# A hybrid decoder layer on one core: the gated layer's input split before its norm is known

## The chip, the cores and the metric

The kernel runs on one core of a Trainium2 chip. The metric is the time of one execution on the device in microseconds (us). The engines are named as the profile names them: PE (TensorE), DVE (VectorE), ACT (ScalarE), POOL (GpSimd) and SP (SyncE, which issues the transfers).

## The reference, cut to what matters

```python
def rmsnorm(x, g):
    y = x * rsqrt(mean(x * x, axis=-1, keepdims=True) + EPS)
    return y * g

x  = x + W_out [RMSNorm_A(oA) | RMSNorm_B(oB)]                 # 1024 x 1024, gives x1
h2 = rmsnorm(x, norm_ffn_g)
gate = causal_dwconv(h2 @ w_gate, ffn_conv_w) + ffn_conv_b     # 3 taps along the sequence
x  = x + (silu(gate) * (h2 @ w_up)) @ w_down                   # D_FF = 2816
return rmsnorm(x, norm_final_g)
```

There are 1024 tokens and 1024 channels, everything in float32. Everything ahead of the first line (the input projection, the attention heads, the short convolution) is the same in both kernels.

## The kernel before, in words

**Layout.** Activations lie transposed: channels on the 128 partitions, the 1024 tokens along the free dimension. So `F1[:, X1 + d, :]` is the d-th block of 128 channels of x1, and 1/rms, which differs from token to token, is the same on all partitions and differs along the row.

**Products.** Every float32 product is made of three of a narrower type: both sides are split into a high part (a copy, ACT) and a low part (the value less the high part, DVE or POOL), and PE adds high*high, high*low and low*high. A "unit" is a block of weights of 128 x 1024. `load` (SP) brings it into `raw`, `split_hi` (ACT, line 304) and `split_lo` (DVE, line 311) make `wh` and `wl`, in a ring of three slots: a slot is free again when PE has done the unit three before it. `unit_tile` multiplies one 128 x 128 block of a unit with one block of channels, in six matmuls of 512 columns (lines 319, 320, 323); a unit is eight such tiles and leaves a 128 x 1024 result in a pair of PSUM banks. Each unit counts up `unit_done`.

**The end of the mixing half.** The output projection is eight units, OUT0 to OUT0 + 7. For each, `residual` on DVE adds the result to x1 (line 861), ACT squares it (`residual_square`, line 603), and DVE adds the square to `ACC` (line 867). The last square stays by itself.

**The norm.** `norm_sums` (line 240) lets PE sum the squares over the partitions, once for `ACC`, once for the last square. `norm_dve` makes 1/rms from the sums with a few small instructions (lines 263 to 283) and writes it into a diagonal matrix in `RB` (line 271); ACT has the square root in between (line 255). `norm_spread` (line 249) multiplies that matrix with ones, which gives 1/rms on all partitions, in PSUM pair 3.

**The gated layer.** DVE makes the eight blocks of h2 from x1, the norm's weight and pair 3 (line 879), ACT makes the high parts (line 614), DVE the even low parts (line 290) and POOL the odd ones (line 460). `two_units` multiplies the first gate unit and the first up unit tile by tile as the blocks come. From there PE takes pairs of feature blocks: gate, up, gate, up, and then `down`, two units of `w_down` for the pair before. `gated` on ACT and DVE works on one feature block f, whose place in its pair is e: ACT scales the gate's result and adds the bias (line 621), DVE adds two shifted taps (lines 889, 892), ACT takes silu (line 627), DVE multiplies with the up result (line 897), ACT and DVE split the product (lines 631, 899). `add_down` (line 909) adds the eight results of `down` to x1. The orders are written out by hand, each engine runs its list in order, and semaphores tie them.

Of the kernel before, what the change touches and what calls it, by code (L numbers as in the profile page):

```python
# [27 lines left out]
ALU = mybir.AluOpType  # L28
ACT = mybir.ActivationFunctionType
# [86 lines left out]
def hybrid_layer(nc, xT, w_units, w_cmp1, w_cmp2, params_d, consts_d, masks_d, alibi_q, alibi_k, outT):  # L116
    with ExitStack() as ctx:
# [3 lines left out]
        def sem(name):  # L121
            return ctx.enter_context(nc.semaphore(name))
# [65 lines left out]
        def f32(ap):  # L188
            return ap.bitcast(F32)
# [34 lines left out]
                                                       sem("ma_hi"), sem("ma_lo"))  # L224
        x1_ready, x1sq_ready, acc1_ready = sem("x1_ready"), sem("x1sq_ready"), sem("acc1_ready")
        g_tap, taps_ready, silu_ready, a_ready, a_hi, a_lo = (sem("g_tap"), sem("taps_ready"), sem("silu_ready"),
                                                              sem("a_ready"), sem("a_hi"), sem("a_lo"))
# [120 lines left out]
        m_lo = lambda k: R1[:, 4 + k, :] if k < 4 else R2[:, k, :]  # L348

        OT_PAIRS = [(OUT0 + 2) % 3, 3] * 2  # L350

# [14 lines left out]
        T1 = [F1[:, 0, :], F1[:, 1, :]]  # L366
        SA = [F1[:, 2, :], F1[:, 3, :]]
        ACC = F1[:, 4, :]
        SQ = [F1[:, 13, :], F1[:, 14, :]]
# [53 lines left out]
        def _(pool):  # L423
# [33 lines left out]
            nc.gpsimd.memset(ACC, 0.0).then_inc(acc_clear, 1)  # L457
            for k in range(1, KT, 2):
                pool.wait_ge(h_hi_ready, k + 1)
                nc.gpsimd.tensor_tensor(h_lo(k), F1[:, k % 4, :], f32(h_hi(k)), ALU.subtract).then_inc(h_lo_ready, 1)  # L460
            nc.gpsimd.memset(ACC, 0.0).then_inc(acc_clear, 1)

        @block.scalar
        def _(act):
# [130 lines left out]

            def residual_square(base, coef, i, k):
                split_hi(act, base + 2, coef, i, k)
                _, _, n = at(base, coef, i, k)
                d = n - OUT0
                act.wait_ge(x1_ready, d + 1)  # L600
                if not isinstance(d, int) or d:
                    act.wait_ge(acc1_ready, d)
                nc.scalar.activation(SQ[0], F1[:, bass.ds(X1 + d, 1), :].rearrange("p o t -> p (o t)"), ACT.Square)\
                    .then_inc(x1sq_ready, 1)

            residual_square(OUT0, 0, 0, 0)
            with act.Fori(0, 2) as i:
                for k in range(3):
                    residual_square(OUT0 + 1, 3, i, k)
            residual_square(OUT0 + 7, 0, 0, 0)  # L610
            norm_act(act, 2)
            for k in range(KT):
                act.wait_ge(h_ready, k + 1)
                nc.scalar.activation(h_hi(k), F1[:, k % 4, :], ACT.Copy).then_inc(h_hi_ready, 1)

            def gated(base, coef, i, k, e, f, par_pair, down):

                _, _, n = at(base, coef, i, k)
                split_hi(act, base + 2, coef, i, k)
                act.wait_ge(unit_done, n + 1)  # L620
                nc.scalar.activation(T1[e], pair(2 * e), ACT.Identity, scale=par(P_FCW + 3 * f + 2), bias=par(P_FCB + f))\  # L621
                    .then_inc(g_tap, 1)
# [27 lines left out]
        def _(dve):  # L650
# [203 lines left out]

            def residual(base, coef, i, k, summed=True):
                split_lo(dve, base + 2, coef, i, k)
                _, _, n = at(base, coef, i, k)
                d = n - OUT0
                dve.wait_ge(unit_done, n + 1)
                x1 = F1[:, bass.ds(X1 + d, 1), :].rearrange("p o t -> p (o t)")  # L860
                nc.vector.tensor_tensor(x1, pair((base + k) % 3), x1, ALU.add).then_inc(x1_ready, 1)
                if not summed:
                    return
                dve.wait_ge(x1sq_ready, d + 1)
                if not isinstance(d, int) or d:
                    dve.wait_ge(acc1_ready, d)
                nc.vector.tensor_tensor(ACC, ACC, SQ[0], ALU.add).then_inc(acc1_ready, 1)

            residual(OUT0, 0, 0, 0)
            with dve.Fori(0, 2) as i:  # L870
                for k in range(3):
                    residual(OUT0 + 1, 3, i, k)
            residual(OUT0 + 7, 0, 0, 0, summed=False)
            norm_dve(dve, steps, 2, D, 2)
            dve.wait_ge(rb_ready, 3)
            for k in range(KT):
                if k > 3 and k % 2:
                    dve.wait_ge(h_lo_ready, k // 2 - 1)
                nc.vector.scalar_tensor_tensor(F1[:, k % 4, :], F1[:, X1 + k, :], par(P_GFFN + k), pair(3),
                                               ALU.mult, ALU.mult).then_inc(h_ready, 1)  # L880
                if k % 2:
                    even_lo(dve, k - 1, 0, F1[:, (k - 1) % 4, :])

            def gated(base, coef, i, k, e, f, par_pair):
                _, _, n = at(base, coef, i, k)
                split_lo(dve, base + 2, coef, i, k)
                dve.wait_ge(g_tap, f + 1)
                gate = pair(2 * e)
                steps.add(nc.vector.scalar_tensor_tensor(T1[e][:, 1:], gate[:, 0:T - 1], par(P_FCW + 3 * f + 1),  # L889
# [5 lines left out]
                dve.wait_ge(unit_done, n + 2)  # L895
                dve.wait_ge(silu_ready, f + 1)
                nc.vector.tensor_tensor(SA[e], SA[e], pair(2 * e + 1), ALU.mult).then_inc(a_ready, 1)  # L897
# [42 lines left out]
        def _(pe):  # L940
# [226 lines left out]
            pe.wait_ge(acc1_ready, N_OUT - 1)  # L1167
            norm_sums(ACC, 8, whole=False)
            pe.wait_ge(x1sq_ready, N_OUT)
            norm_sums(SQ[0])  # L1170
            norm_spread(pe, 2)
            pe.wait_ge(x1_ready, N_OUT)
            two_units(pe, FFN0, 0)
            for k in (2, 3):
                unit_matmuls(pe, FFN0, 0, 0, k, k, h_hi, h_lo)

# [28 lines left out]
            with pe.Fori(0, 5) as i:  # L1205
                for s in range(2):
                    base = FFN0 + 4 + 6 * s
                    f = 4 * i + 2 * s + 2
                    for k in range(4):
                        if k % 2 == 0:  # L1210
                            pe.wait_ge(a_ready, f - 2 + k // 2 + 1)
                        unit_matmuls(pe, base, 12, i, k, k, h_hi, h_lo)
                    pe.wait_ge(a_lo, f)
# [113 lines left out]
```

## Time and profile before

| | |
|---|---|
| median of 3 runs | 1520.31 us (1517.73 to 1522.61) |
| the profiled execution | 1520.41 us, of which the profile's span is 1518.7 us |
| PE busy | 1449.0 us (95%) |
| DVE, ACT, POOL busy | 719.8, 446.1, 65.9 us |
| mean granted TensorE clock | 0.967 |
| products by unit (lines 319, 320, 323), PE busy | 470.6 + 469.0 + 371.1 us |

Busy time is summed over the span, and since PE works on several matmuls at once, a busy PE is not PE at its peak. The chain of work that ended last has PE for 88% of the span, DVE for 5%, and time in which nothing that the profile shows was waited for ("issue") for 3%. The granted clock is a share of 2.4 GHz: 1.00 is the upper of the two levels, 0.50 the lower (1.2 GHz), and a value between is a mean over a stretch that has both.

### The profile page before, as it was taken

What the parts mean: (1) busy time and instruction counts of PE and PEld (TensorE: products, weight loads), DVE (VectorE), ACT (ScalarE), POOL (GpSimd) and SP (SyncE); (2) the same over time, 40 slices, a digit from 0 to 9 for tenths busy, and PEclk for the clock granted to TensorE, in tenths of its full rate; (3) what the DMA queues carried; (4) which work ended last, traced back from release to release, by engine and by line L of the source; (5) the groups of instructions that cost most, each with busy time, mean ns of one, the idle gap of its engine ahead of it and who ended that gap; (6) DMA issues with size and microseconds to landing.
All of it is one profiled execution on the core that took longest, in us unless ns stands there. A gap on an engine that the chain in (4) does not pass through costs nothing.

```text
span 1518.7 us, 17439 instructions
## 1 busy us (share of the span) xinstructions
PE 1449.0 (95%) x6656; PEld 1149.8 (76%) x6670; DVE 719.8 (47%) x882; ACT 446.1 (29%) x625; POOL 65.9 (4%) x56
## 2 busy tenths in 40 slices
PE   7999999999897998989989999999999999999995
PEld 6788888876565765668868888888888888888874
DVE  6433512496564955653353434344343434434356
ACT  5211101405776047842132111212112121111211
POOL 0010000001110001110020000000000000000000
PEclk9999999799997999999989999999999999999997
DMA  5111120000000030012102110211111111110102
GB/s 207 55 62 42 56 97 0 9 1 3 1 1 6 1 114 0 1 56 70 42 14 69 42 56 28 65 45 46 50 41 55 55 42 44 53 49 34 55 0 110
DMA packets 18686, 67.62 MB, mean 45 GB/s; under 512 B 2088, under 2 KB 2856, under 8 KB 18472
## 3 DMA queue, kind: packets, MB, share of 16 engines
q1 hardware_dynamic: 18396, 66.03, 12.9%
q0 software_dynamic: 240, 0.93, 0.4%
q8 instruction: 32, 0.52, 0.2%
q14 instruction: 18, 0.15, 0.0%
HBM read 63.01 MB, written 4.19 MB: 44 GB/s over the span
## 4 chain that ended last, share of the span: by engine, by line
PE 88%; DVE 5%; issue 3%; POOL 2%; ACT 1%; DMA 1%; DVEq 0%; SPq 0%; ACTq 0%; POOLq 0%
PE PS L319 18%; PE PS L320 18%; PE PS L323 18%; PE PS L1195 5%; PE PS L1199 5%; PE PS L1196 5%; PE PS L1021 3%; PE PS L1022 2%; PE PS L1117 2%; PE PS L1118 2%; PE PS L1119 1%; PE PS L1098 1%; PE PS L1099 1%; DVE nmax L774 1%; PE PS L1003 1%
## 5 line engine op out<-in xcount | busy, mean ns | idle before, releaser
L319 PE MATMUL PS<-R,wh 128*128 128x512 f32 x1200 | 470.6, 392 | 17.0 <-DVE wl L311 11.3
L320 PE MATMUL PS<-R,wh 128*128 128x512 f32 x1200 | 469.0, 391 | 0.0
L323 PE MATMUL PS<-R,wl 128*128 128x512 f32 x1200 | 371.1, 391 | 0.0
L319 PEld LDWEIGHTS PS<-R,wh 128*128 128x128 f32 x1200 | 226.5, 189 | 66.5 <-DVE wl L311 11.7
L320 PEld LDWEIGHTS PS<-R,wh 128*128 128x128 f32 x1200 | 226.6, 189 | 47.5 <-issue 0.5
L323 PEld LDWEIGHTS PS<-R,wl 128*128 128x128 f32 x1200 | 226.4, 189 | 47.4
L304 ACT ACTIVATE wh<-raw 128x1024 fp32r<-128x1024 f32 x97 | 102.0, 1051 | 260.3 <-PE PS L1199 174.0
L909 DVE TENSOR_TENSOR F<-PS,F 128x1024 f32<-128x1024 f32 x88 | 107.6, 1223 | 92.0 <-PE PS L1199 92.0
L1195 PE MATMUL PS<-R,wh 128*128 128x512 f32 x352 | 137.0, 389 | 1.1 <-DVE wl L311 1.1
L1196 PE MATMUL PS<-R,wh 128*128 128x512 f32 x352 | 136.9, 389 | 0.0
L826 DVE TENSOR_TENSOR wl<-raw,wh 128x512 fp32r<-128x512 f32 x148 | 102.8, 697 | 60.9 <-ACT raw L570 59.3
L311 DVE TENSOR_TENSOR wl<-raw,wh 128x1024 fp32r<-128x1024 f32 x97 | 118.7, 1231 | 1.7 <-ACT wh L304 1.7
L889 DVE SCALAR_TENSOR_TENSOR F<-PS,params,F 128x1023 f32<-128x1023 f32 x22 | 28.2, 1283 | 179.9 <-ACT F L621 179.9
L1199 PE MATMUL PS<-R,wl 128*128 128x512 f32 x352 | 108.4, 389 | 0.0
L774 DVE TENSOR_REDUCE nmax<-PS 128x1 f32<-128x64 f32 (+4 forms) x192 | 91.4, 539 | 17.3 <-PE PS L1035 16.2
L569 ACT ACTIVATE wh<-PS 128x512 fp32r<-128x512 f32 x148 | 91.2, 616 | 22.9 <-PE PS L1099 10.9
L570 ACT ACTIVATE raw<-PS 128x512 f32<-128x512 f32 x148 | 91.7, 620 | 0.0
L1021 PE MATMUL PS<-R 128*128 128x512 f32 (+4 forms) x208 | 87.0, 418 | 2.5 <-DVE R L769 1.8
L621 ACT ACTIVATE F<-PS,params 128x1024 f32<-128x1024 f32 x22 | 26.6, 1207 | 191.8 <-PE PS L323 191.8
L897 DVE TENSOR_TENSOR F<-F,PS 128x1024 f32<-128x1024 f32 x22 | 26.9, 1221 | 115.0 <-PE PS L323 114.9
L1117 PE MATMUL PS<-wh,R 128*65 128x512 f32 x148 | 68.8, 465 | 13.0 <-ACT PBm L576 6.2
L1022 PE MATMUL PS<-R 74*128 74x512 f32 (+4 forms) x208 | 79.4, 387 | 0.0
(141 smaller groups left out, 1372.0 us busy)
## 6 DMA issues: line engine op xcount, KB each, us to landing
raw<-in_w_units SPq DMA_DIRECT2D x97, 512.0 KB, 3.4
F<-in_xT SPq DMA_DIRECT2D x16, 512.0 KB, 8.4
outT<-F SPq DMA_DIRECT2D x8, 512.0 KB, 3.1
F<-in_w_cmp SPq DMA_DIRECT2D x1, 2048.0 KB, 7.7
masks<-in_masks POOLq DMA_DIRECT2D x1, 448.0 KB, 4.9
R<-in_alibi_q POOLq DMA_DIRECT2D x2, 160.0 KB, 4.5
R<-R SPq DMA_DIRECT2D x4, 48.0 KB
R<-in_alibi_k POOLq DMA_DIRECT2D x1, 136.0 KB, 3.5
```

What stands on the lines that cost most here:

```text
L311: nc.vector.tensor_tensor(wl[:, slot, :], raw[:, slot, :], f32(wh[:, slot, :]), ALU.subtract)\
L319: nc.tensor.matmul(out, w_h, hi(kt)[:, cols], start=first, stop=False)
L320: nc.tensor.matmul(out, w_h, lo(kt)[:, cols], start=False, stop=False)
L323: last = nc.tensor.matmul(out, w_l, hi(kt)[:, cols], start=False, stop=end)
L774: return nc.vector.tensor_reduce(nmax[:, br, i, h:h + 1], pair(2 * (b % 2) + unit)[:, col:col + count], AX.X, ALU.max, negate=True)
L826: nc.vector.tensor_tensor(PTL[s % 4], EB[s % 4], f32(PTH[s % 4]), ALU.subtract).then_inc(pt_lo, 1)
L909: nc.vector.tensor_tensor(x1, pair(DOWN_PAIRS[d]), x1, ALU.add).then_inc(down_added, 1)
L1021: nc.tensor.matmul(out, QA[:, i, h, :], KA[:, key:key + count], start=True, stop=False)
L1022: nc.tensor.matmul(out, QB[0:DH + AR, i, h, :], KB[0:DH + AR, key:key + count], start=False, stop=not masked)
L1195: nc.tensor.matmul(out, w_h, act_at(par_pair, a, 0)[:, cols], start=a == 0, stop=False)
L1196: nc.tensor.matmul(out, w_h, act_at(par_pair, a, 1)[:, cols], start=False, stop=False)
L1199: last = nc.tensor.matmul(out, w_l, act_at(par_pair, a, 0)[:, cols], start=False, stop=a == 1)
```

## The change

The gated layer's input is no longer h2 but n = x1 times the norm's weight, without 1/rms. Since 1/rms belongs to a token, and a token is a column of every product here, it can be multiplied in behind the products.

- ACT and DVE split n (`next_hi`, `next_lo`): blocks 0 to 3 during the output projection, one behind each of its first four units, blocks 4 to 7 behind its last. n lies in `R1`: blocks 0 to 3 in parts that were free, 4 to 7 where the output projection's input was.
- PE takes the first four tiles of the up unit and of the gate unit right behind the sums of `ACC`, then the sums of the last square, then four tiles, the spread of 1/rms, four tiles. Before, both sums, the spread and the making of h2 came ahead of all sixteen.
- ACT copies 1/rms from PSUM pair 3 to `RB`, where the diagonal matrix was.
- In `gated`, DVE multiplies the gate's result with 1/rms (`GR`), ahead of the taps, which now read SBUF, as ACT's scaling does. POOL multiplies silu's result with 1/rms, ahead of DVE's product with the up result: 22 instructions of 128 x 1024.
- The making of h2 (8 instructions on DVE), its split (8 on ACT, 4 on DVE, 4 on POOL) go. The loops over the output projection's units on ACT and DVE are written out. POOL's clearing of `ACC` comes behind the norm's sums.

```diff
+        n_hi, n_lo = (lambda k: R1[:, (k + 8 if k < 4 else k - 4), :]), (lambda k: R1[:, (k + 12 if k < 4 else k), :])
+        GR = [F1[:, 13, :], F1[:, 14, :]]
...
-            for k in range(1, KT, 2):
-                pool.wait_ge(h_hi_ready, k + 1)
-                nc.gpsimd.tensor_tensor(h_lo(k), F1[:, k % 4, :], f32(h_hi(k)), ALU.subtract).then_inc(h_lo_ready, 1)
+            pool.wait_ge(ss_ready, 3)
             nc.gpsimd.memset(ACC, 0.0).then_inc(acc_clear, 1)
+            pool.wait_ge(rn_ready, 1)
+            for f in range(FT):
+                pool.wait_ge(silu_ready, f + 1)
+                nc.gpsimd.tensor_tensor(SA[f % 2], SA[f % 2], RB, ALU.mult).then_inc(sr_ready, 1)
...
+            def next_hi(d):
+                nc.scalar.activation(n_hi(d), F1[:, X1 + d, :], ACT.Copy, scale=par(P_GFFN + d)).then_inc(n_hi_ready, 1)
...
+            for d in range(N_OUT):
+                split_hi(act, OUT0 + d + 2, 0, 0, 0)
+                residual_square(d)
+                if d < 4:
+                    next_hi(d)
+            for d in range(4, N_OUT):
+                next_hi(d)
             norm_act(act, 2)
-            for k in range(KT):
-                act.wait_ge(h_ready, k + 1)
-                nc.scalar.activation(h_hi(k), F1[:, k % 4, :], ACT.Copy).then_inc(h_hi_ready, 1)
+            act.wait_ge(rb_ready, 3)
+            nc.scalar.activation(RB, pair(3), ACT.Copy).then_inc(rn_ready, 1)
...
-                act.wait_ge(unit_done, n + 1)
-                nc.scalar.activation(T1[e], pair(2 * e), ACT.Identity, scale=par(P_FCW + 3 * f + 2), bias=par(P_FCB + f))\
+                act.wait_ge(gr_ready, f + 1)
+                nc.scalar.activation(T1[e], GR[e], ACT.Identity, scale=par(P_FCW + 3 * f + 2), bias=par(P_FCB + f))\
                     .then_inc(g_tap, 1)
...
+            def next_lo(d):
+                dve.wait_ge(n_hi_ready, d + 1)
+                nc.vector.scalar_tensor_tensor(n_lo(d), F1[:, X1 + d, :], par(P_GFFN + d), f32(n_hi(d)), ALU.mult,
+                                               ALU.subtract).then_inc(n_lo_ready, 1)
...
+            for d in range(N_OUT):
+                residual(d)
+                if d < 4:
+                    dve.wait_ge(x1_ready, d + 1)
+                    next_lo(d)
+            dve.wait_ge(x1_ready, N_OUT)
+            for d in range(4, N_OUT):
+                next_lo(d)
             norm_dve(dve, steps, 2, D, 2)
-            dve.wait_ge(rb_ready, 3)
...
+            dve.wait_ge(rn_ready, 1)
...
+                dve.wait_ge(unit_done, n + 1)
+                gate = GR[e]
+                nc.vector.tensor_tensor(gate, pair(2 * e), RB, ALU.mult).then_inc(gr_ready, 1)
+                dve.wait_ge(gr_ready, f + 1)
                 dve.wait_ge(g_tap, f + 1)
-                gate = pair(2 * e)
...
-                dve.wait_ge(silu_ready, f + 1)
+                dve.wait_ge(sr_ready, f + 1)
...
             norm_sums(ACC, 8, whole=False)
+
+            def early_tile(a, kt):
+                pe.wait_ge(n_lo_ready, kt + 1)
+                last = unit_tile((FFN0 + a) % RING, a, n_hi, n_lo, kt, kt == 0, kt == KT - 1)
+                if kt == KT - 1:
+                    last.then_inc(unit_done, 1)
+
+
+            pe.wait_ge(unit_lo, FFN0 + 2)
+            for a in (1, 0):
+                if a == 0:
+                    pe.wait_ge(x1_ready, N_OUT)
+                for kt in range(4):
+                    early_tile(a, kt)
             pe.wait_ge(x1sq_ready, N_OUT)
             norm_sums(SQ[0])
-            norm_spread(pe, 2)
-            pe.wait_ge(x1_ready, N_OUT)
-            two_units(pe, FFN0, 0)
+            for kt in range(4, KT):
+                for a in range(2):
+                    early_tile(a, kt)
+                if kt == 5:
+                    norm_spread(pe, 2)
+            pe.wait_ge(rn_ready, 1)
             for k in (2, 3):
-                unit_matmuls(pe, FFN0, 0, 0, k, k, h_hi, h_lo)
+                unit_matmuls(pe, FFN0, 0, 0, k, k, n_hi, n_lo)
```

PE between the output projection and the third unit of the gated layer, before, with what each row waits for (the sums of `ACC`, the sums of the last square, the spread, and the first tile of `two_units`):

```order
L240 MATMUL PS<-consts,F 128x1 [waits acc1_ready]
L240 MATMUL PS<-consts,F 128x1 x7
L240 MATMUL PS<-consts,F 128x1 [waits x1sq_ready]
L240 MATMUL PS<-consts,F 128x1 x7
L249 MATMUL PS<-PBm,consts 128x512 [waits diag_ready] x2
L319 MATMUL PS<-R,wh 128x512 [waits h_even_ready,unit_lo,x1_ready]
```

And the same place in the changed kernel, whose line 242 is `norm_sums`, 251 `norm_spread` and 321 the first matmul of a tile; of each run of tiles the first row stands here:

```order
L242 MATMUL PS<-consts,F 128x1 [waits acc1_ready]
L242 MATMUL PS<-consts,F 128x1 x7
L321 MATMUL PS<-R,wh 128x512 [waits n_lo_ready,unit_lo]
L321 MATMUL PS<-R,wh 128x512 [waits n_lo_ready,x1_ready]
L242 MATMUL PS<-consts,F 128x1 [waits x1sq_ready]
L242 MATMUL PS<-consts,F 128x1 x7
L251 MATMUL PS<-PBm,consts 128x512 [waits diag_ready] x2
L321 MATMUL PS<-R,wh 128x512 [waits unit_lo,rn_ready]
```

Eight tiles moved ahead of the second sums, four between these and the spread, and four between the spread and the wait for the copy of 1/rms (`rn_ready`).

DVE in one feature block of the loop, before (line 311 splits weights):

```order
L889 SCALAR_TENSOR_TENSOR F<-PS,params,F 128x1023
L892 SCALAR_TENSOR_TENSOR F<-PS,params,F 128x1022
L311 TENSOR_TENSOR wl<-raw,wh 128x1024 [waits unit_done,unit_hi]
L897 TENSOR_TENSOR F<-F,PS 128x1024 [waits silu_ready,unit_done]
L899 TENSOR_TENSOR R<-F,R 128x1024 [waits a_hi]
```

The same in the changed kernel (line 896 is the product of the gate's result with 1/rms, 899 and 902 the taps, 313 the weight split, 907 the product with the up result):

```order
L896 TENSOR_TENSOR F<-PS,PBm 128x1024 [waits unit_done]
L899 SCALAR_TENSOR_TENSOR F<-F,params 128x1023
L902 SCALAR_TENSOR_TENSOR F<-F,params 128x1022
L313 TENSOR_TENSOR wl<-raw,wh 128x1024 [waits unit_done,unit_hi]
L907 TENSOR_TENSOR F<-F,PS 128x1024 [waits sr_ready,unit_done]
L909 TENSOR_TENSOR R<-F,R 128x1024 [waits a_hi]
```

One instruction more stands ahead of the taps, the taps read SBUF alone, and the product with the up result waits for POOL (`sr_ready`) where it waited for ACT.

## Rows read from the trace of the kernel before

**Rows 1.** Windows view: start:end, length, busy of PE, PEld, DVE, ACT, POOL; PEclk.

```profile
755.40:770.00 14.60, 7.58 (x38) 4.83 (x36) 7.54 (x14) 3.38 (x4) 0.15 (x1) 0.68 0.00 0
1075.00:1140.00 65.00, 65.00 (x288) 53.84 (x287) 26.16 (x23) 12.58 (x12) 0.00 (x0) 1.00 0.16 48
```

**Rows 2.** Timeline of PE, projection to gated layer: start, duration, line, [idle before, releaser].

```profile
755.39 1.84 PE L240 MATMUL PS<-consts,F 128*128 128x1 f32 x16
757.95 1.95 PE L240 MATMUL PS<-consts,F 128*128 128x1 f32 x16 [0.73 <-ACT F L603]
762.38 3.78 PE L249 MATMUL PS<-PBm,consts 128*128 128x512 f32 x4 [2.48 <-DVE PBm L271]
769.98 0.76 PE L319 MATMUL PS<-R,wh 128*128 128x512 f32 x1 [3.81 <-DVE R L290]
...
774.87 0.40 PE L319 MATMUL PS<-R,wh 128*128 128x512 f32 x1
...
793.95 0.39 PE L319 MATMUL PS<-R,wh 128*128 128x512 f32 x1
```

**Rows 3.** Timeline of PE in the input projection, whose norm stands among tiles.

```profile
32.16 1.84 PE L240 MATMUL PS<-consts,F 128*128 128x1 f32 x16
...
35.34 0.40 PE L319 MATMUL PS<-R,wh 128*128 128x512 f32 x1
...
38.09 1.88 PE L249 MATMUL PS<-PBm,consts 128*128 128x512 f32 x4
...
41.19 0.40 PE L319 MATMUL PS<-R,wh 128*128 128x512 f32 x1
```

**Rows 4.** Windows view of that stretch, columns as in rows 1.

```profile
30.00:42.00 12.00, 12.00 (x59) 9.49 (x58) 3.18 (x9) 2.73 (x4) 1.61 (x2) 1.00 0.23 40
```

**Rows 5.** Timeline of DVE in the norm ahead of the gated layer.

```profile
759.94 0.18 DVE L263 TENSOR_REDUCE small<-PS 128x8 f32<-128x16 f32 x1 [3.12 <-PE PS L240]
...
761.64 1.29 DVE L271 TENSOR_TENSOR PBm<-consts,small 128x512 f32<-128x512 f32 x2
```

**Rows 6.** Timeline of ACT: a scaled copy, a copy from PSUM, one feature block.

```profile
5.65 1.15 ACT L468 ACTIVATE R<-F,params 128x1024 fp32r<-128x1024 f32 x1
...
40.00 1.03 ACT L487 ACTIVATE F<-PS 128x1024 f32<-128x1024 f32 x1 [5.48 <-PE PS L249]
...
1109.88 1.21 ACT L621 ACTIVATE F<-PS,params 128x1024 f32<-128x1024 f32 x1 [7.82 <-PE PS L323]
...
1113.98 1.06 ACT L627 ACTIVATE F<-F 128x1024 f32<-128x1024 f32 x1 [1.96 <-DVE F L892]
```

**Rows 7.** Timeline of DVE in the same feature block and the down results behind it.

```profile
1111.24 1.28 DVE L889 SCALAR_TENSOR_TENSOR F<-PS,params,F 128x1023 f32<-128x1023 f32 x1 [7.75 <-ACT F L621]
...
1113.87 1.22 DVE L311 TENSOR_TENSOR wl<-raw,wh 128x1024 fp32r<-128x1024 f32 x1
1120.55 1.22 DVE L897 TENSOR_TENSOR F<-F,PS 128x1024 f32<-128x1024 f32 x1 [5.46 <-PE PS L323]
...
1124.04 1.22 DVE L909 TENSOR_TENSOR F<-PS,F 128x1024 f32<-128x1024 f32 x1
...
1128.70 1.23 DVE L909 TENSOR_TENSOR F<-PS,F 128x1024 f32<-128x1024 f32 x1 [1.19 <-PE PS L1199]
```

**Rows 8.** Timeline of POOL: a product and a difference of 128 x 1024.

```profile
76.81 3.31 POOL L432 TENSOR_TENSOR F<-F 128x1024 f32<-128x1024 f32 x1 [21.16 <-DVE F L697]
...
780.48 2.39 POOL L460 TENSOR_TENSOR R<-F,R 128x1024 fp32r<-128x1024 f32 x1 [1.13 <-ACT R L614]
```

**Rows 9.** Timeline of DVE: weight splits at the times of rows 8.

```profile
76.64 1.22 DVE L311 TENSOR_TENSOR wl<-raw,wh 128x1024 fp32r<-128x1024 f32 x1
...
781.38 2.57 DVE L311 TENSOR_TENSOR wl<-raw,wh 128x1024 fp32r<-128x1024 f32 x1 [0.91 <-ACT wh L304]
```

**Rows 10.** Timeline of DVE early in the output projection.

```profile
692.44 1.22 DVE L311 TENSOR_TENSOR wl<-raw,wh 128x1024 fp32r<-128x1024 f32 x1
...
701.32 1.23 DVE L861 TENSOR_TENSOR F<-PS,F 128x1024 f32 x1 [2.77 <-PE PS L323]
```

More of the change, by code:

```diff
@@ L225, in hybrid_layer @@
         x1_ready, x1sq_ready, acc1_ready = sem("x1_ready"), sem("x1sq_ready"), sem("acc1_ready")
+        n_hi_ready, n_lo_ready, rn_ready, gr_ready, sr_ready = (sem("n_hi_ready"), sem("n_lo_ready"), sem("rn_ready"),
+                                                                sem("gr_ready"), sem("sr_ready"))
         g_tap, taps_ready, silu_ready, a_ready, a_hi, a_lo = (sem("g_tap"), sem("taps_ready"), sem("silu_ready"),
@@ L594, in _, with residual_square @@
                 nc.scalar.activation(m_hi(k), pair(OT_PAIRS[k]), ACT.Copy, scale=par(P_GOUT + k)).then_inc(ma_hi, 1)
[L596 to L599, printed above, removed]
+            def next_hi(d):
+                nc.scalar.activation(n_hi(d), F1[:, X1 + d, :], ACT.Copy, scale=par(P_GFFN + d)).then_inc(n_hi_ready, 1)
+            def residual_square(d):
                 act.wait_ge(x1_ready, d + 1)
-                if not isinstance(d, int) or d:
+                if d:
                     act.wait_ge(acc1_ready, d)
[L603 to L610, printed above, removed]
+                nc.scalar.activation(SQ[0], F1[:, X1 + d, :], ACT.Square).then_inc(x1sq_ready, 1)
+            for d in range(N_OUT):
[5 more added lines that the diff above has]
+                next_hi(d)
             norm_act(act, 2)
-            for k in range(KT):
-                act.wait_ge(h_ready, k + 1)
-                nc.scalar.activation(h_hi(k), F1[:, k % 4, :], ACT.Copy).then_inc(h_hi_ready, 1)
+            act.wait_ge(rb_ready, 3)
+            nc.scalar.activation(RB, pair(3), ACT.Copy).then_inc(rn_ready, 1)
             def gated(base, coef, i, k, e, f, par_pair, down):
@@ L853, in _ @@
             dve.wait_ge(acc_clear, 2)
[L855 to L862, printed above, removed]
+            def next_lo(d):
+                dve.wait_ge(n_hi_ready, d + 1)
+                nc.vector.scalar_tensor_tensor(n_lo(d), F1[:, X1 + d, :], par(P_GFFN + d), f32(n_hi(d)), ALU.mult,
+                                               ALU.subtract).then_inc(n_lo_ready, 1)
@@ L863, in residual @@
+            def residual(d):
+                split_lo(dve, OUT0 + d + 2, 0, 0, 0)
+                dve.wait_ge(unit_done, OUT0 + d + 1)
+                x1 = F1[:, X1 + d, :]
+                nc.vector.tensor_tensor(x1, pair((OUT0 + d) % 3), x1, ALU.add).then_inc(x1_ready, 1)
+                if d == N_OUT - 1:
                     return
                 dve.wait_ge(x1sq_ready, d + 1)
-                if not isinstance(d, int) or d:
+                if d:
                     dve.wait_ge(acc1_ready, d)
@@ L867, in residual @@
                 nc.vector.tensor_tensor(ACC, ACC, SQ[0], ALU.add).then_inc(acc1_ready, 1)
[L869 to L873, printed above, removed]
-            norm_dve(dve, steps, 2, D, 2)
-            dve.wait_ge(rb_ready, 3)
[L876 to L882, printed above, removed]
+            for d in range(N_OUT):
[3 more added lines that the diff above has]
+                    next_lo(d)
@@ L1211, in _ @@
                             pe.wait_ge(a_ready, f - 2 + k // 2 + 1)
-                        unit_matmuls(pe, base, 12, i, k, k, h_hi, h_lo)
+                        unit_matmuls(pe, base, 12, i, k, k, n_hi, n_lo)
                     pe.wait_ge(a_lo, f)
```

## The prediction

> **What bounds the kernel now.** I read the windows view first, by stages. In the gated layer's steady state PE is busy for all of 65.00 us at clock 1.00, and DVE for 26.16 us of it [rows 1]: there only PE's own work counts, and other engines have more than half their time free. The one stretch near the change where PE stands is between the output projection and the gated layer: 7.58 us busy of 14.60, mean clock 0.68 [rows 1]. The timeline of PE says why. Behind the last tile of the projection come the sums (755.39), an idle 0.73 us for the last square, sums again, 2.48 us idle for the diagonal matrix, the spread (3.78 us), and 3.81 us idle until the first block of h2 is split; the first tile starts at 769.98 [rows 2]. The reader is to see there a chain from engine to engine, each waiting for the last, and behind it a slow start: the third tile starts at 774.87, so two tiles took 4.89 us. From there to the first tile of the third unit, at 793.95, are 14 tiles [rows 2]: 19.08 / 14 = 1.363 us a tile. So this stage lasts from 755.39 to 793.95, 38.56 us, for 16 tiles that need 21.81 us at that rate.
>
> **What the change makes of this stage.** All 16 tiles stay, and so do the two sums and the spread, but they now stand among tiles. The trace has the same thing already: in the input projection the sums start at 32.16 and the second tile behind them at 35.34, the spread at 38.09 and the second tile behind it at 41.19 [rows 3]. With one tile of 1.363 us between, the sums cost 35.34 - 32.16 - 1.36 = 1.82 us and the spread 41.19 - 38.09 - 1.36 = 1.74 us. The granted clock there is 1.00 throughout, with PE busy for all 12.00 us [rows 4].
>
> The new stage, if nothing is waited for: sums 1.82 (to 757.21), eight tiles 10.90 (768.11), sums 1.82 (769.93), four tiles 5.45 (775.38), spread 1.74 (777.12), four tiles 5.45. The third unit starts at 782.58 where it started at 793.95: **11.37 us earlier**. By parts: 7.02 us of idle time go, the spread falls by 2.04 us (3.78 to 1.74), the first two tiles by 4.89 - 2.73 = 2.16 us, the sums by 0.15 us (1.84 and 1.95 to 1.82 each).
>
> **Is something waited for?** Each wait by its cover:
> - The first eight tiles need n's blocks 0 to 3, split during the projection. There DVE gets 1.28 us more per unit (priced as a tap, the same kind of instruction [rows 7]) and ACT a scaled copy of 1.15 us [rows 6], in each of the first four. The narrowest place is the first two units: the split of a later unit's weights stood at 692.44, and PE's next result came at 701.32 [rows 10]. Two units' additions, 2 x 1.28 plus 2 x 1.15, move it by under 5 us of these 8.9. Nothing. The transfers behind that split wait for it too and move by as much; they run three units ahead.
> - Blocks 4 to 7: the last square is done at 757.95, as PE's sums show [rows 2]; then four scaled copies of 1.15 and a last low part of 1.28, with hand-overs to about 764. PE wants block 4 at 769.93. Covered by 6 us.
> - The diagonal matrix: PE waited 2.48 us for it behind the sums [rows 2], which is DVE's chain from 759.94 to 761.64 and half of the two instructions there [rows 5]. It will be there by 769.93 + 3.1 = 773.1, and is wanted at 775.38.
> - The copy of 1/rms and the next weights: spread to 777.2, copy 1.03 [rows 6], then on ACT the high part of the third unit's weights (1.06, priced as silu's copy-like pass [rows 6]) and on DVE, behind its wait for the copy, the low part 1.22 [rows 7]. With hand-overs of 0.1 that is 780.9, wanted at 782.58. This is the thinnest cover, 1.7 us; without it PE would stand by what is missing, at most 3.6 us.
>
> **What it costs in the steady state.** Take one feature block, time 0 being the end of its gate unit (1109.88 [rows 6]). Before, ACT's scaling takes 1.21, the first tap starts at 1.36, the weight split behind both taps at 3.99, silu at 4.10 for 1.06, and the product with the up result waits for PE until 10.67 [rows 6, 7]. Now DVE's product with 1/rms comes first, priced as the addition from PSUM, 1.22 [rows 7]; everything moves by that and one hand-over of 0.12. Silu ends at about 6.5, and POOL follows. Its price is bounded by the two rows of its shape, 2.39 and 3.31 us [rows 8]. I take 2.39, because the 3.31 has a cause: that instruction started 0.17 us behind a weight split on DVE that ran until 77.86 [rows 9], and 0.9 us is what was left of it. So 1/rms is in silu's result at about 9.0 (9.9 by the other end), and DVE wants it at 10.67: 1.6 us of cover, or 0.7. Behind that there is another: the first addition of a down result ends at 1125.26, and PE's third down block, which needs it, starts 2 x 1.363 ahead of its end at 1128.70, so at 1125.97 [rows 7]: 0.6 us. The 22 products on DVE and on POOL cost nothing, since PE is never late; without that cover, each pair would cost what is missing.
>
> POOL and DVE can also hold each other up: a weight split that started 0.90 us behind POOL's difference took 2.57 us instead of 1.22, and the one just named held POOL's product [rows 8, 9]. On DVE the taps and the weight split now end at about 6.5, when POOL starts. If they meet after all, POOL ends one split later, at 10.2, still ahead of 10.67, so the sum stays.
>
> The Trainium skill speaks against the change at this point ("SBUF — State Buffer", "Who interferes with whom"): a VectorE instruction with two SBUF inputs and a GpSimd instruction that reads SBUF lock each other out for a whole instruction, so by it the taps, which read PSUM and SBUF before and only SBUF now, join the weight split among those that can hold POOL. The trace agrees for the split (2.57 us), and shows no tap beside a POOL instruction. By that rule a tap in POOL's way (1.28 us) adds to a chain that has 1.6 us left, which is part of why the slower rival below keeps a chance.
>
> **The sum.** The profiled execution took 1520.41 us (span 1518.7), 0.10 above the median of the runs. 1520.41 - 11.4 = **1509.0 us**, 0.75% faster.
>
> **Rivals.**
> - **Late norm.** The idle time is not removed but moved: PE stands for the diagonal matrix and for the copy. At worst nothing is covered, 2.48 + 3.6 = 6.1 us, which leaves 5.3: 1515.1. For it: the thin 1.7 us. Against: four tiles stand ahead of the spread and four behind it. A partial case, 1 to 3 us, gives 1510 to 1512.
> - **Clock.** The sums are thin work, and PE could fall to 1.2 GHz behind each. Two tiles at the lower level cost 2.16 us more [rows 2], so up to three times that, 1515.5. Against it: clock 1.00 through the same pattern [rows 4]; before, the clock fell only in the stretch with 7 us of idle time.
> - **Slower: POOL on the path.** POOL's product, with the lock, is late for the product with the up result and so for PE's third down block, in the second feature block of each pair. It decides from 2.39 + 1.6 + 0.6 = 4.6 us an instruction. To end 0.3% above the time before, ten down stages have to give back 11.4 + 4.6 = 16 us, 1.6 each, so POOL would have to take 6.2 us, twice the longest row of this shape. Then 1525 and more.
> - **It doesn't do what it says:** the early tiles wait for something that comes only with the norm. PE's rows in the order show no such wait ahead of the third unit, where `rn_ready` stands, and that is the late-norm case.
>
> **How the numbers follow.** 0.3% (4.6 us) is about what a measurement of this kernel can tell from no change. The forecast gets 0.84, with 1506 to 1512 around it (run spread of some 2 us to each side, and up to 1 us of waits or better hand-over); the late norm 0.07, of which 0.03 falls within 0.3% (above 1515.8, where it is worse than worked out or meets the clock), and the clock 0.04, of which 0.03 does; POOL on the path 0.05, of which a fifth ends within 0.3%. So faster 0.89, same 0.07, slower 0.04. The range, 1505.5 to 1513.0, holds the forecast and the partial cases of the first two rivals.
>
> **What would show it.** Right: in PE's timeline sixteen tiles without a gap between the first sums and the third unit, which starts near 782.6; no clock below 1.00 there; the spread at under 2 us; POOL with 22 products of about 2.4 us, each ended before the up product, whose idle time still names PE. Wrong: an idle time on PE that names the copy of 1/rms or the diagonal matrix; a PEclk below 1.00 between 755 and 783; the up product on DVE waiting for POOL, and PE's down tiles for DVE.

## The result and the profile after

The changed kernel's median was 1508.67 us (1503.47 to 1510.79, 7 runs), that of the kernel before 1519.71 us (1515.35 to 1522.61, 7 runs): a ratio of 0.9931, 95% interval 0.9911 to 0.9950. It is 0.7% faster, and 1509.0 us had been forecast.

The timeline of PE in the changed kernel, from the first sums to the third unit of the gated layer (columns as in [rows 2]; line 242 is `norm_sums`, 251 the spread, 321 the first matmul of a tile):

```profile
758.12 1.84 PE L242 MATMUL PS<-consts,F 128*128 128x1 f32 x16
...
770.85 1.84 PE L242 MATMUL PS<-consts,F 128*128 128x1 f32 x16
772.55 0.49 PE L321 MATMUL PS<-R,wh 128*128 128x512 f32 x1
...
774.03 0.40 PE L321 MATMUL PS<-R,wh 128*128 128x512 f32 x1
...
778.14 1.88 PE L251 MATMUL PS<-PBm,consts 128*128 128x512 f32 x4
779.45 0.79 PE L321 MATMUL PS<-R,wh 128*128 128x512 f32 x1
...
785.35 0.39 PE L321 MATMUL PS<-R,wh 128*128 128x512 f32 x1
```

No row of PE from the first to the last of these has an idle time. The stage lasts 785.35 - 758.12 = 27.23 us, where it was 38.56 [rows 2]: 11.33 us less. The windows view says the same, PE busy for all of it at clock 1.00, where the gap before stood at 0.68 [rows 1]:

```profile
758.12:785.35 27.23, 27.23 (x134) 22.36 (x133) 11.63 (x16) 7.41 (x8) 0.96 (x1) 1.00 0.03 8
```

From the third unit to the final sums it is 1483.05 - 785.35 = 697.70 us, and before it was 1491.65 - 793.95 = 697.70. The last two rows here are the final sums of the two kernels, before and then after:

```profile
1491.65 7.53 PE L240 MATMUL PS<-consts,F 128*128 128x1 f32 x48
```

```profile
1483.05 6.26 PE L242 MATMUL PS<-consts,F 128*128 128x1 f32 x48
```

The two profiled executions differ by 9.6 us (1520.41 to 1510.79), not by 11.33, for two reasons that lie outside what the change touches. The stage began 2.73 us later (758.12 for 755.39), and the end, from the final sums on, was 1.0 us shorter (26.05 us of span for 27.05). PE was already 2.75 us late at 679.80 (677.05 in the kernel before), ahead of the first instruction that the change adds. In the profiles of this study the stage began between 745.76 and 760.53. This is why the experiments are read by the length of the stage and by ratios of many runs, and not by the difference of two executions. In the six profiles whose kernels have the changed kernel's stage (its own, e4, e5, e6, e10, e11) the stage took 27.23 us each time. Where the clock falls in it, it repeats less well: up to 0.8 us, as e8 and e12 show below. The kernel before has one profile.

In the steady state, DVE and POOL in one feature block of the changed kernel (line 896 is the product of the gate's result with 1/rms, 907 that with the up result):

```profile
1101.06 1.23 DVE L896 TENSOR_TENSOR F<-PS,PBm 128x1024 f32<-128x1024 f32 x1 [6.17 <-PE PS L325]
1104.01 1.29 DVE L899 SCALAR_TENSOR_TENSOR F<-F,params 128x1023 f32<-128x1023 f32 x1 [1.72 <-ACT F L629]
1105.44 1.28 DVE L902 SCALAR_TENSOR_TENSOR F<-F,params 128x1022 f32<-128x1022 f32 x1
1106.64 1.22 DVE L313 TENSOR_TENSOR wl<-raw,wh 128x1024 fp32r<-128x1024 f32 x1
1111.94 1.22 DVE L907 TENSOR_TENSOR F<-F,PS 128x1024 f32<-128x1024 f32 x1 [4.09 <-PE PS L325]
```

```profile
1107.90 2.39 POOL L469 TENSOR_TENSOR F<-F,PBm 128x1024 f32<-128x1024 f32 x1 [19.28 <-ACT F L635]
```

POOL's product ends at 1110.29, and the up result, which DVE still names as what it waited for, comes at 1111.9: 1.65 us of cover are left.

### The profile page after: what moved, and what is told of

Read it like the earlier page. It is cut to its first block, busy times and chain, and to the rows that moved or that the text cites. A ratio compares the mean times of both kernels' runs of the same rounds, so it can differ in the third digit from the quotient of the medians.

```text
span 1509.1 us, 17457 instructions
## 1 busy us (share of the span) xinstructions
PE 1446.8 (96%) x6670; PEld 1149.7 (76%) x6670; DVE 741.4 (49%) x900; ACT 447.5 (30%) x626; POOL 109.0 (7%) x74
## 4 chain that ended last, share of the span: by engine, by line
PE 89%; DVE 4%; issue 2%; POOL 2%; ACT 1%; DMA 1%; DVEq 0%; SPq 0%; ACTq 0%; POOLq 0%
PE PS L321 18%; PE PS L322 18%; PE PS L325 18%; PE PS L1222 5%; PE PS L1226 5%; PE PS L1223 5%; PE PS L1031 3%; PE PS L1032 2%; PE PS L1127 2%; PE PS L1129 1%; PE PS L1128 1%; PE PS L1108 1%; PE PS L1109 1%; DVE nmax L782 1%; PE PS L1013 1%
## 5 line engine op out<-in xcount | busy, mean ns | idle before, releaser
L469 POOL TENSOR_TENSOR F<-F,PBm 128x1024 f32<-128x1024 f32 x22 | 52.6, 2392 | 610.4 <-ACT F L635 610.4
L896 DVE TENSOR_TENSOR F<-PS,PBm 128x1024 f32<-128x1024 f32 x22 | 26.9, 1224 | 135.2 <-PE PS L325 135.2
L629 ACT ACTIVATE F<-F,params 128x1024 f32<-128x1024 f32 x22 | 27.4, 1245 | 207.6 <-DVE F L896 207.6
```

## The experiments

The stages, from the first sums (in e7 the first tile) to the third unit, and the times. Each ratio is to runs of the kernel before that were made beside that row's runs, and it is not the quotient of the medians. Those runs had medians of 1517.31 us (26 runs, beside e1 to e4), 1518.10 (11, e5 to e7) and 1517.26 (19, e8 to e10).

| run | stage, us | median, us | ratio to the kernel before |
|---|---|---|---|
| before | 38.56 | 1519.71 (7 runs) | 1 |
| changed | 27.23 | 1508.67 (7) | 0.9931 (0.9911 to 0.9950) |
| e1 PE's old order | 35.99 | 1514.03 (10) | 0.9967 (0.9942 to 0.9993) |
| e8 e1, norm first | 33.50 | 1511.94 (10) | 0.9965 (0.9943 to 0.9987) |
| e12 e8, clearing late | 34.31 | 1509.43 (1) | |
| e3 late split | 32.18 | 1510.80 (8) | 0.9958 (0.9930 to 0.9986) |
| e2 before, PE kept busy | 37.52 | 1516.35 (10) | 0.9987 (0.9968 to 1.0005) |
| e9 e2, between the sums too | 37.32 | 1516.50 (10) | 0.9989 (0.9970 to 1.0008) |
| e7 one sum | 25.38 | 1504.44 (6) | 0.9902 (0.9877 to 0.9926) |

The ratios follow the stages: e1, e8, e3 and the changed kernel save 2.6, 5.1, 6.4 and 11.3 us of stage, and 0.3, 0.35, 0.4 and 0.7% of the time. But each interval reaches 3 to 4 us to either side, so the ratios can't tell e1, e8 and e3 from one another. What is said of those differences rests on the stages, of one profile each.

**PE's order by itself.** e1 keeps n and its early split, and takes back the order on PE.

```diff
             norm_sums(ACC, 8, whole=False)
...
-            pe.wait_ge(unit_lo, FFN0 + 2)
-            for a in (1, 0):
-                if a == 0:
-                    pe.wait_ge(x1_ready, N_OUT)
-                for kt in range(4):
-                    early_tile(a, kt)
             pe.wait_ge(x1sq_ready, N_OUT)
             norm_sums(SQ[0])
-            for kt in range(4, KT):
+            norm_spread(pe, 2)
+            pe.wait_ge(unit_lo, FFN0 + 2)
+            pe.wait_ge(x1_ready, N_OUT)
+            for kt in range(KT):
                 for a in range(2):
                     early_tile(a, kt)
-                if kt == 5:
-                    norm_spread(pe, 2)
```

> The changed kernel with PE's order of before: both sums and the spread ahead of all sixteen tiles, kt by kt; n is still split early and 1/rms still multiplied in behind. Theory (the gain is idle time and half clock, and the order on PE removes most of it): the waits for the last square (0.73 us) and the diagonal matrix (2.48) and the 3.78 us spread come back, only the 3.81 us for h2 stay away; PE's stage from the first sums to the third unit is 32.6 to 34.7 us (27.2 in the changed kernel, 38.6 before), so the time is 5.4 to 7.5 us above the changed kernel's. Rival (the gain is that h2 is no longer made, and the order is of no matter): stage near 27 to 28 us, time as the changed kernel's.

The rival fell: the stage is 35.99 us, most of the way back. But it is 1.3 us past the theory's upper end too. PE's timeline in e1 shows where:

```profile
754.03 2.57 PE L242 MATMUL PS<-consts,F 128*128 128x1 f32 x16 [0.73 <-ACT F L611]
762.35 3.48 PE L251 MATMUL PS<-PBm,consts 128*128 128x512 f32 x4 [5.75 <-DVE PBm L273]
```

PE waited 5.75 us for the diagonal matrix, not 2.48: DVE's list has the four low parts of blocks 4 to 7 ahead of the norm. e8 puts the norm first, on ACT and on DVE.

```diff
+            norm_act(act, 2)
             for d in range(4, N_OUT):
                 next_hi(d)
-            norm_act(act, 2)
...
+            norm_dve(dve, steps, 2, D, 2)
             for d in range(4, N_OUT):
                 next_lo(d)
-            norm_dve(dve, steps, 2, D, 2)
```

> As e1_old_order, but DVE and ACT do the norm's small instructions ahead of the split of n's blocks 4 to 7 (in the changed kernel these four splits come first, which cost e1_old_order 5.75 us of idle time on PE where 2.48 were expected). Theory (e1's surplus is that queue order, the rest is as worked out): PE waits 2.5 us for the diagonal matrix, the stage is 36.0 - 3.3 = 32.8 us, time 5.5 us above the changed kernel's. Rival (the surplus is something else, such as the low clock): stage stays near 36 us.

The stage is 33.50 us (752.28 to 785.78), so the surplus was mostly that queue order, and PE's wait fell to 3.10 us, not to 2.5. The missing 0.6 us is in DVE's timeline in e8, whose second row took 0.17 us in the kernel before, and in POOL's, which clears `ACC` at that moment:

```profile
756.91 0.17 DVE L265 TENSOR_REDUCE small<-PS 128x8 f32<-128x16 f32 x1 [3.20 <-PE PS L242]
757.12 0.72 DVE L268 TENSOR_SCALAR small<-small 128x8 f32<-128x8 f32 x1
```

```profile
756.86 0.95 POOL L465 MEMSET F<- 128x1024 f32 x1 [96.08 <-PE PS L242]
```

e12 moves the clearing behind the copy of 1/rms.

```diff
-            pool.wait_ge(ss_ready, 3)
+            pool.wait_ge(rn_ready, 1)
             nc.gpsimd.memset(ACC, 0.0).then_inc(acc_clear, 1)
-            pool.wait_ge(rn_ready, 1)
```

> As e8_norm_first, with POOL's clearing of ACC behind the copy of 1/rms instead of behind the sums. In e8 PE waited 3.10 us for the diagonal matrix where 2.48 were expected, and DVE's first small product of the norm took 0.72 us instead of 0.17, with POOL's clearing beside it. Theory (the clearing holds DVE's instruction up): 0.17 us again, PE's wait 2.5 us, stage 32.9 us where e8 had 33.5. Rival (another cause): 0.72 and 3.1 us stay.

DVE's instruction took 0.17 us again and PE's wait was 2.56, in e12's timelines:

```profile
756.03 0.17 DVE L268 TENSOR_SCALAR small<-small 128x8 f32<-128x8 f32 x1
```

```profile
753.11 2.60 PE L242 MATMUL PS<-consts,F 128*128 128x1 f32 x16 [0.73 <-ACT F L610]
758.27 3.78 PE L251 MATMUL PS<-PBm,consts 128*128 128x512 f32 x4 [2.56 <-DVE PBm L273]
```

So the clearing was the cause of the missing 0.6 us. The stage is 34.31 all the same, not 32.9, because the second sums took 2.60 us for e8's 1.95 and the first two tiles 4.75 for 4.05, at the lower clock: it took back more than the clearing had cost. In the changed kernel the same row of DVE took 0.79 us, and PE did not wait for it.

**The early split.** e3 splits n's blocks 0 to 3 behind the last unit, like the others.

```diff
-                if d < 4:
-                    next_hi(d)
-            for d in range(4, N_OUT):
+            for d in range(N_OUT):
                 next_hi(d)
...
-                if d < 4:
-                    dve.wait_ge(x1_ready, d + 1)
-                    next_lo(d)
             dve.wait_ge(x1_ready, N_OUT)
-            for d in range(4, N_OUT):
+            for d in range(N_OUT):
                 next_lo(d)
```

> The changed kernel, but n's blocks 0 to 3 are split behind the last unit too, as blocks 4 to 7 are, not during the projection. Theory: the first tile waits for ACT's last square, one scaled copy and DVE's low part, so it starts 3.3 us later behind the sums; the later tiles are covered; stage 30.5 us, or up to 2.2 us more if the idle time lowers the clock; time 3.3 to 5.5 us above the changed kernel's. Rival (the early split is of no matter, since the norm's chain sets the end): stage 27.2, time as the changed kernel's.

The stage is 32.18 us, 4.95 more than in the changed kernel. The first tile waited 3.25 us, and the first two tiles took 4.42 us where the changed kernel's took 2.86, at the lower clock. e3's windows, the idle stretch and the one behind it:

```profile
752.70:755.90 3.20, 0.00 (x0) 0.00 (x1) 1.40 (x2) 3.20 (x4) 0.00 (x0) 1.00 0.01 3
755.90:760.00 4.10, 4.07 (x11) 3.24 (x12) 4.10 (x4) 4.10 (x5) 0.00 (x0) 0.58 0.00 0
```

Without the early split 5 us of the 11 go, so PE's order alone does not give the gain.

**The clock by itself.** e2 is the kernel before with matmuls in PE's gaps whose results nobody reads.

```diff
             norm_sums(SQ[0])
...
+            pe.wait_ge(unit_lo, FFN0 + 1)
+            keep_busy(10)
             norm_spread(pe, 2)
+            keep_busy(15)
```

> The kernel before, with 10 matmuls of 128x512 whose results nobody reads between the second sums and the spread, and 15 between the spread and the first tile, in PE's idle time. Theory (PE's idle time lowers the clock, and that is what makes the spread 3.78 us and the first two tiles 4.89): spread under 2.1 us, first two tiles near 2.7, stage 34.3 to 35 us instead of 38.6, time about 4 us below the kernel before. Rival (the spread and the first tiles are slow for another cause, the thin sums or DVE and POOL beside them): stage 38.6 us or longer, time as before.

It missed: the stage is 37.52. The first two tiles (766.17 to 768.98) did take 2.8 us, at clock 1.00, so their slowness in the kernel before had been the clock. The spread took 2.49 us, with part of it still at the lower clock. But the clock fell earlier than in the kernel before, within the second sums, and the added matmuls ran at the lower level and held up the spread: the diagonal matrix was there by 758.6, and the spread started at 759.86. e2's windows, from the second sums on and in the first two tiles:

```profile
753.00:755.60 2.60, 2.54 (x17) 2.54 (x18) 0.00 (x0) 0.01 (x1) 0.00 (x0) 0.74 0.00 0
755.60:757.50 1.90, 1.90 (x5) 1.51 (x6) 1.40 (x8) 0.21 (x1) 0.00 (x0) 0.50 0.00 0
757.50:760.00 2.50, 2.50 (x7) 1.92 (x7) 1.11 (x2) 0.00 (x0) 0.00 (x0) 0.50 0.00 0
...
766.00:768.00 2.00, 1.83 (x8) 1.58 (x9) 2.00 (x3) 0.75 (x1) 1.97 (x1) 1.00 0.00 0
```

e9 adds three of them between the two sums (here against e2).

```diff
             norm_sums(ACC, 8, whole=False)
...
+            keep_busy(3)
             pe.wait_ge(x1sq_ready, N_OUT)
             norm_sums(SQ[0])
...
-            keep_busy(10)
+            keep_busy(9)
```

> As e2_warm_before (the kernel before with matmuls whose results nobody reads), but 3 of them between the two sums already, 9 behind the second sums, 15 behind the spread. In e2 the clock fell within the second sums (0.74), ahead of the matmuls meant to hold it, which then ran at 0.50 and made the spread late. Theory (PE's thin and idle time together lower the clock, and with that the spread and the first tiles): if it now stays at 1.00, the sums take 1.84 us, the spread 1.9, the stage 34.3 to 34.8 us (38.6 before, 37.5 in e2), time 4 us below the kernel before. Rival (the thin sums lower it whatever stands between them): a clock below 1.00 within the sums again, stage 36.5 to 38 us.

The rival held: the clock fell within the second sums again, with PE busy on both sides, in e9's windows:

```profile
762.20:763.10 0.90, 0.90 (x6) 0.50 (x5) 0.00 (x0) 0.84 (x1) 0.00 (x0) 1.00 0.00 0
763.10:765.70 2.60, 2.60 (x18) 2.60 (x17) 0.00 (x0) 0.00 (x0) 0.00 (x0) 0.69 0.00 0
```

So the clock can fall in thin matmuls without any idle time of PE: here it did in the second of two runs of sixteen close together, and with eight tiles between the two, as in the changed kernel, it did not. The trace of the kernel before has such a fall too, in another part, where PE runs sixty matmuls of 128x1 from 271.86 us on and has no idle time until 287.9:

```profile
276.00:278.00 2.00, 2.00 (x12) 2.00 (x11) 0.00 (x0) 1.95 (x3) 0.00 (x0) 0.51 0.06 0
```

Why the clock fell within the second sums in e1, e2 and e12 and only behind them in the kernel before and e8, whose PE does the same up to there, stays open.

**The products behind.** e4 leaves 1/rms out of the gated layer: no product on DVE, none on POOL.

```diff
-                act.wait_ge(gr_ready, f + 1)
-                nc.scalar.activation(T1[e], GR[e], ACT.Identity, scale=par(P_FCW + 3 * f + 2), bias=par(P_FCB + f))\
+                act.wait_ge(unit_done, n + 1)
+                nc.scalar.activation(T1[e], pair(2 * e), ACT.Identity, scale=par(P_FCW + 3 * f + 2), bias=par(P_FCB + f))\
...
-                nc.vector.tensor_tensor(gate, pair(2 * e), RB, ALU.mult).then_inc(gr_ready, 1)
...
-                nc.gpsimd.tensor_tensor(SA[f % 2], SA[f % 2], RB, ALU.mult).then_inc(sr_ready, 1)
```

> The changed kernel without the two products by 1/rms in each of 22 feature blocks: it leaves 1/rms out of the gated layer, ACT and the taps read PSUM again, POOL does nothing there. Theory (these 22 instructions on DVE and 22 on POOL are hidden behind PE): from the third unit to the final sums 697.7 us as in both kernels, time as the changed kernel's within 0.3%. Rival (some of the gain is given back in the steady state): this stretch is shorter, time lower by 1 us or more.

From the third unit (772.99) to the final sums (1470.70) it is 697.71 us, the same to 0.01 as in the kernel before and the changed one. The median of 1505.97 us (7 runs) has a ratio to the kernel before of 0.9930 (0.9910 to 0.9951), the changed kernel's own. The 44 products cost nothing. e5 and e6 make POOL's product two and three times, to find where it would decide. The edit of e5 (e6 has one product and one wait more):

```diff
+                nc.gpsimd.tensor_tensor(SA[f % 2], SA[f % 2], RB, ALU.mult).then_inc(sp_ready, 1)
+                pool.wait_ge(sp_ready, 1 * f + 1)
                 nc.gpsimd.tensor_tensor(SA[f % 2], SA[f % 2], RB, ALU.mult).then_inc(sr_ready, 1)
```

> The changed kernel with POOL's product by 1/rms made twice in a row in each feature block: the up branch is multiplied by 1/rms once too often. Theory (POOL's product has 1.65 us of cover until the up result and 0.6 us more until PE's third down block, so it decides from 4.6 us): two products and a hand-over are 4.9 us, DVE's product with the up result waits for POOL by 0.8 to 0.9 us in the second feature block of each pair, and PE by 0.2 to 0.4 us in each of ten pairs; 2 to 4 us above the changed kernel. Rival (POOL is on no path): no wait of PE, time as the changed kernel's; rival (no second cover): 8 to 9 us above.

> As the run with two products, but three: the up branch is multiplied by 1/rms twice too often. Theory: 2.47 us more per feature block than with two, all of it past the covers, so PE waits 2.7 us in each of ten pairs, 25 to 29 us above the changed kernel. Rival (POOL is on no path): as the changed kernel.

The waits came as the theory had them, in the view of PE's waits (total, times, longest), of e5 and then of e6:

```profile
PE PS L1225 <- DVE F L922: 2.8, 10, 0.3
```

```profile
PE PS L1227 <- DVE F L924: 27.7, 10, 2.9
```

With two products DVE waits for POOL in all 22 blocks, and PE for DVE in ten, 0.28 us each; with three it is 2.77 each. But what it costs missed. The third unit and the final sums of e5, and then of e6:

```profile
777.43 0.39 PE L322 MATMUL PS<-R,wh 128*128 128x512 f32 x1
...
1480.93 5.61 PE L243 MATMUL PS<-consts,F 128*128 128x1 f32 x48
```

```profile
775.83 0.39 PE L322 MATMUL PS<-R,wh 128*128 128x512 f32 x1
...
1510.52 7.56 PE L243 MATMUL PS<-consts,F 128*128 128x1 f32 x48
```

From one to the other it is 703.50 and 734.69 us, 5.8 and 37.0 more than 697.70, where 2 to 4 and 25 to 29 were expected. So a stop of PE costs more than the idle time that the view counts. A pair of feature blocks with a wait of 0.28 us is 0.57 us longer than in the changed kernel (65.85 for 65.28), and one with 2.75 is 3.04 longer (68.32), 0.29 more each time. And behind four of e6's ten stops the pair took another 1.5 to 1.7 us, at a mean granted clock of 0.97 to 0.98 where the others have 1.00: there the clock fell behind the stop. Two products and a hand-over take 4.9 us, so POOL's instruction decides from about 4.6 us by the waits, as worked out, and from about 4.3 by the length of the pairs (4.9 less 0.57); the real one takes 2.39. The total times of e5 and e6, 1508.05 and 1539.32 us, are of one execution each, and e5's stage began 7.9 us earlier than the changed kernel's. The slower rival's mechanism exists, and POOL's one product is far from it.

**Taps beside POOL.** e10 adds a product on POOL that nobody reads, started with ACT's scaling.

```diff
+                pool.wait_ge(gr_ready, f + 1)
+                nc.gpsimd.tensor_tensor(masks[:, 0:1024], RB, RB, ALU.mult)
                 pool.wait_ge(silu_ready, f + 1)
```

> The changed kernel with one more product of 128x1024 on POOL per feature block, which nobody reads, started when DVE's product with 1/rms is done, so that it runs beside ACT's scaling and the first tap. Theory (a tap that reads two operands from SBUF and a POOL product that reads SBUF exclude each other): the first tap takes 2.2 to 2.5 us instead of 1.28, silu and POOL's own product come 1 us later, still ahead of the up result (1.65 us of cover), so no new wait of PE and the time is the changed kernel's. Rival (taps and POOL do not meet): the first tap stays at 1.28 us.

This was inconclusive. The added product took 1.89 us and overlapped the first tap by 0.23, which then took 1.33 instead of 1.28. e11 adds a second one behind it.

> As e10_tap_beside_pool, but two such products on POOL in a row. In e10 the product took 1.89 us, not 2.39, and ended 0.23 us behind the start of the first tap, which took 1.33 us instead of 1.28: too little overlap to decide. With two, the second falls due inside the first tap. Theory (taps and POOL's reads exclude each other): the second product waits for the tap and takes 2.7 us or more where the first takes 1.89, or the taps take 2 us and more. Rival (they do not meet): both products 1.89, taps 1.28 and 1.28.

POOL and then DVE in one feature block of e11 (lines 470 and 472 are the added products, 905 and 908 the taps):

```profile
1071.70 1.89 POOL L470 TENSOR_TENSOR masks<-PBm 128x1024 bf16<-128x1024 f32 x1 [34.09 <-DVE F L902]
1073.67 2.75 POOL L472 TENSOR_TENSOR masks<-PBm 128x1024 bf16<-128x1024 f32 x1
```

```profile
1073.36 1.31 DVE L905 SCALAR_TENSOR_TENSOR F<-F,params 128x1023 f32<-128x1023 f32 x1 [1.74 <-ACT F L635]
1074.82 2.69 DVE L908 SCALAR_TENSOR_TENSOR F<-F,params 128x1022 f32<-128x1022 f32 x1
```

The first tap held the second product (2.75 for 1.89), and that product held the second tap (2.69 for 1.28), each until the other instruction's end, and nearly the same in all 22 blocks. So the rule of the Trainium skill ("SBUF — State Buffer", "Who interferes with whom") holds for the taps too, as the trace of before could not show; the changed kernel is spared because POOL starts when DVE's instructions of that kind are done. PE lost nothing by it either: from the third unit to the final sums it was 697.72 us in e10 and 697.75 in e11. Their times, 1501.12 and 1502.11 us, are of one execution each.

**A better version.** e7 lets DVE add the last square to `ACC`, and PE sums once.

```diff
-                if d == N_OUT - 1:
-                    return
...
-            norm_dve(dve, steps, 2, D, 2)
+            norm_dve(dve, steps, 2, D)
...
-            pe.wait_ge(acc1_ready, N_OUT - 1)
-            norm_sums(ACC, 8, whole=False)
...
-            pe.wait_ge(x1sq_ready, N_OUT)
-            norm_sums(SQ[0])
+            pe.wait_ge(acc1_ready, N_OUT)
+            norm_sums(ACC)
```

> The changed kernel, but DVE adds the last square to ACC too, so PE sums once, between the eighth and the ninth tile; the sums ahead of the first tile go. Theory (in this stage PE is the only bound, so what is taken from PE counts in full): stage 25.4 us instead of 27.2, time 1.8 us below the changed kernel's. Rival (DVE's one addition more makes the low parts or the norm late): an idle time on PE that names DVE, and no gain.

The stage is 25.38 us (754.53 to 779.91), 1.85 less, with no idle time. Its median of 1504.44 us (6 runs) has a ratio to the kernel before of 0.9902 (0.9877 to 0.9926). That beats the kernel before; against the changed kernel the intervals overlap, and it is the stage that shows the 1.8 us (in one profile).

## Why the prediction was right

- **What bounds it.** Right: the time went where PE had stood or run at the lower clock, and the rest of the gated layer stayed at 697.70 us.
- **The stage.** 27.2 us and an end 11.37 us earlier were forecast; 27.23 and 11.33 were measured. The prices from the input projection's norm held: the sums cost 774.03 - 770.85 = 3.18 us less a tile, 1.82, and the spread had the same 1.88 us record as in [rows 3]. The clock held, which was the rival's point (1.00 in this kernel's profile). That the median came within 0.4 us of the forecast is partly luck, since the runs of the changed kernel lie 7 us apart.
- **The covers.** All held, but two were not what the text took them to be. The diagonal matrix was priced with DVE free once the sums are done. It was, but only because the low parts of blocks 4 to 7, which stand ahead of the norm in DVE's list, were done by 766.7, 6 us ahead of the norm's first instruction at 772.72; e1 shows that queue order costing 3.3 us when the cover is gone. And the moved clearing on POOL, to which the text gave no price, made the norm's chain 0.6 us longer, also under cover. The step that the text left out is the same both times: what else stands on DVE's and POOL's lists beside the norm. DVE in the changed kernel, the low parts, the first two rows of the norm and the weight split of the next item:

```profile
761.78 4.87 DVE L865 SCALAR_TENSOR_TENSOR R<-F,params,R 128x1024 fp32r<-128x1024 f32 x4 [2.24 <-ACT R L605]
772.72 0.18 DVE L265 TENSOR_REDUCE small<-PS 128x8 f32<-128x16 f32 x1 [6.07 <-PE PS L242]
772.93 0.79 DVE L268 TENSOR_SCALAR small<-small 128x8 f32<-128x8 f32 x1
...
782.11 1.22 DVE L313 TENSOR_TENSOR wl<-raw,wh 128x1024 fp32r<-128x1024 f32 x1 [5.77 <-issue]
```

- **The thinnest cover.** The low part of the third unit's weights started at 782.11 and took 1.22, so it was done 2.0 us ahead of the unit at 785.35; 1.7 had been worked out.
- **The steady state.** The 44 products cost nothing (e4), and the threshold of 4.6 us for POOL was right to some tenths (e5, e6). The slower rival's price, and e5's and e6's after it, put a wait of PE at its idle time alone, which e5 shows to be 0.29 us too little for each stop. One wait on POOL did appear, 2.6 us of DVE's in the first feature block, where the up unit ends right behind the gate unit; PE did not wait for it. A small reading was off too: at the start of the 3.31 us product, 1.05 us of DVE's split were left, not 0.9 [rows 8, 9]; the 2.39 taken from it was right in all 22 blocks.
- **The rivals.** The late norm and POOL on the path did not come. The clock did not fall in the changed kernel, but the reason "before, the clock fell only in the stretch with 7 us of idle time" was a misreading of the trace: the window at 276 us has it at 0.51 with PE busy throughout, and e2 and e9 show it falling within the sums themselves. The other reason, the same pattern among tiles in the input projection [rows 4], is the one that held.

## What to carry to other kernels

A norm's 1/rms that belongs to a column of the product can be multiplied in behind the product, so that the matrix engine starts on the unscaled input while the norm is still worked out; here the gain was the idle time plus what the clock lost in and behind it, and it needed the split done early as well as the order on PE changed. Price the moved scaling by its cover in the steady state, with the threshold from which it decides. When a wait is covered, list what else stands ahead of its producer in the queues, since that cost comes out when the cover goes. When a wait of PE is not covered, price it above its idle time: e5 and e6 show what a stop costs beside it.

## What was not expected of the hardware

- The clock can fall in thin matmuls without idle time: sixteen of 128x1 behind another sixteen and three full ones ran with PE busy for 2.60 of 2.60 us, at a mean clock of 0.69 (e9), and in the kernel before it fell in a run of sixty.
- A stop of PE for 0.28 us made its pair 0.57 us longer (e5).
- POOL's clearing of 128 x 1024, which only writes, held a DVE instruction of eight columns with one SBUF input: 0.72 us for 0.17 (e8 and e12). Two products of two such tensors beside the same clearing took their usual 0.17 (e7, at 767.97 and 768.17).
- A POOL product whose two inputs are the same tensor, written as bf16, took 1.89 us where one of two float32 tensors took 2.39. Which of the two differences counts was not tried.
